# Decoder layer on 8 cores: the first out-projection's T1 weight sums made from the step's own left half and one right block

### What does this kernel compute?

```python
def _swiglu(x, w_in, w_out):
    a, u = jnp.split(x @ w_in, 2, axis=-1)
    return (jax.nn.silu(a) * u) @ w_out
...
    for i in range(DEPTH):          # DEPTH 1, D_MODEL 1024, D_FF 2816, SEQ 1024
        h = _layer_norm(ALPHA * h + 0.5 * _swiglu(h, ffn1_w_in[i], ffn1_w_out[i]), ln1_g[i], ln1_b[i])
        mix = _token_mix(h, positions, w_mix_in[i], lower_bounds[i], ...)
        h = _layer_norm(ALPHA * h + mix, ln2_g[i], ln2_b[i])
        h = _layer_norm(ALPHA * h + 0.5 * _swiglu(h, ffn2_w_in[i], ffn2_w_out[i]), ln3_g[i], ln3_b[i])
        h = h + jax.nn.sigmoid(h @ ple_w_gate[i]) * (p[i] @ ple_w_proj[i])
```

### What does the change do?

T1 of all units is made from the left half that the unit's own step loaded and from one right block. The second loads of the left blocks of units 0 to 3 are gone. The right blocks of units 0 to 3 are issued once product P3 of the last pair is done, that of unit 4 once P4 is done, and those of units 5 to 9 one behind each load of steps 7 to 11. T1 of units 0 and 1 comes behind step 4 on VectorE, of 2 and 3 behind step 5 (before: behind steps 8 to 11). The load of step 7+x now waits for T1 of unit x for all x below 11, as both use one ring place (before: for x from 4 on). Steps 7 and 8 are loaded after the store of the last pair, not ahead of it.

```diff
@@ -347,13 +347,12 @@
 
 
 
-T1_BEHIND, T1_AFTER = 8, 2
+T1_AT = {4: (0, 1), 5: (2, 3), **{x + 2: (x,) for x in range(RAW_SLOTS, K2)}}
 SUM_OPS = []
 for at in range(4, 3 * K2):
     x = at + 1 - K2
     SUM_OPS += [("T2", x)] * (0 <= x < K2) + [("T4", at - 2 * K2)] * (at >= 2 * K2) + [("T3", x)] * (0 <= x < K2)
-    SUM_OPS += [("T1", at - T1_AFTER)] * (RAW_SLOTS <= at - T1_AFTER < K2)
-    SUM_OPS += [("T1", at - T1_BEHIND)] * (0 <= at - T1_BEHIND < RAW_SLOTS)
+    SUM_OPS += [("T1", x) for x in T1_AT.get(at, ())]
 SUM_AT = {what: n + 1 for n, what in enumerate(SUM_OPS)}
 
 
@@ -426,7 +425,7 @@
 OUT_RAW_OVER = (P5, P5, P2)
 
 
-RIGHT_BLOCK_IN, BLOCKS_IN = 7, 14
+RIGHT_BLOCK_IN = RAW_RING
 
 ODD_BYTES = FORMS * HALF * F32_BYTES
 ARENA = 2 * ODD_BYTES + 8 * HALF * F32_BYTES
@@ -718,7 +717,7 @@
                     last, m = STEPS[at - RAW_RING]
                     if last == "out":
                         sp.wait_ge(tok_ready, X_SPLITS + m + 1)
-                        if RAW_SLOTS <= m < K2:
+                        if m < K2:
                             sp.wait_ge(t_made, SUM_AT["T1", m])
                 if what == "fill":
                     W.load_step(sp, at, slice(0, DM), W.dram[FILL_BASE + n, :, :])
@@ -742,12 +741,7 @@
                 W.load_step(sp, at, right, rows_of(n))
 
             def load_right_block(x):
-                sp.dma_start(weight_sum("T3", x), W.dram[out_unit(x), :, right]).then_inc(K.ring_ready[RIGHT_BLOCK_IN + x - RAW_SLOTS], 16)
-
-            def load_blocks(x):
-
-                for kind, cols in (("T1", left), ("T3", right)):
-                    sp.dma_start(weight_sum(kind, x), W.dram[out_unit(x), :, cols]).then_inc(K.ring_ready[BLOCKS_IN + x], 16)
+                sp.dma_start(weight_sum("T3", x), W.dram[out_unit(x), :, right]).then_inc(K.ring_ready[RIGHT_BLOCK_IN + x], 16)
 
             def store_t4(x):
                 sp.wait_ge(t_made, SUM_AT["T4", x])
@@ -810,23 +804,16 @@
             for at in range(RAW_SLOTS, RAW_RING):
                 made(sp, LAST_PAIR, OUT_RAW_OVER[at - RAW_SLOTS])
                 load_step(at)
-            for at in range(RAW_RING, RAW_RING + 2):
-                load_step(at)
-            store(LAST_PAIR)
+            made(sp, LAST_PAIR, P3)
+            for x in range(RAW_SLOTS):
+                load_right_block(x)
             made(sp, LAST_PAIR, P4)
             load_right_block(4)
-            for at in range(RAW_RING + 2, RAW_RING + 4):
-                load_right_block(at - 4)
+            store(LAST_PAIR)
+            for at in range(RAW_RING, len(STEPS)):
                 load_step(at)
-            load_right_block(7)
-            load_blocks(0)
-            for at in range(K2, len(STEPS)):
-                load_step(at)
-                if at < K2 + 3:
-                    load_blocks(at - K2 + 1)
-                if at == K2:
-                    load_right_block(8)
-                    load_right_block(9)
+                if at < RAW_RING + 5:
+                    load_right_block(at - 2)
                 if at == K2 + 1:
                     store_last_sums()
                     sp.wait_ge(left_stored, 16 * FT)
@@ -1198,11 +1185,8 @@
 
             def weights_sum(kind, x):
                 tile = weight_sum(kind, x)
-                if kind == "T1" and x < RAW_SLOTS:
-                    dve.wait_ge(K.ring_ready[BLOCKS_IN + x], 32)
-                    ins = dve.tensor_tensor(tile, weight_sum("T3", x), tile, ALU.subtract)
-                elif kind == "T1":
-                    dve.wait_ge(K.ring_ready[RIGHT_BLOCK_IN + x - RAW_SLOTS], 16)
+                if kind == "T1":
+                    dve.wait_ge(K.ring_ready[RIGHT_BLOCK_IN + x], 16)
                     W.arrived(dve, FIRST_UNIT + x)
                     ins = dve.tensor_tensor(tile, weight_sum("T3", x), W.raw_place(FIRST_UNIT + x)[0][:, left], ALU.subtract)
                 elif kind == "T4":
@@ -1320,10 +1304,8 @@
                     g_to_lo(STEPS[at][1])
                 if 0 <= x < K2:
                     weights_sum("T3", x)
-                if RAW_SLOTS <= at - T1_AFTER < K2:
-                    weights_sum("T1", at - T1_AFTER)
-                if 0 <= at - T1_BEHIND < RAW_SLOTS:
-                    weights_sum("T1", at - T1_BEHIND)
+                for x in T1_AT.get(at, ()):
+                    weights_sum("T1", x)
                 if at == 6:
                     last_sums()
                 if at in SIDE_AT:
@@ -2626,8 +2608,7 @@
 RING = LENT_SLOTS + RAW_SLOTS + MORE_SLOTS + TT - LENT_SLOTS
 
 
-BLOCK_USES = [(RIGHT_BLOCK_IN <= s < BLOCKS_IN) + 2 * (BLOCKS_IN <= s < BLOCKS_IN + RAW_SLOTS) for s in range(RING)]
-OUT_USES = [EARLY_USES * (s < 6) + (ring_loads(RAW_SLOTS + s, len(STEPS)) if s < MORE_OUT else 0) + BLOCK_USES[s] for s in range(RING)]
+OUT_USES = [EARLY_USES * (s < 6) + (ring_loads(RAW_SLOTS + s, len(STEPS)) if s < MORE_OUT else 0) + (RIGHT_BLOCK_IN <= s < RIGHT_BLOCK_IN + K2) for s in range(RING)]
 
 SPLIT_SLOTS = 2 * SLOTS
```

### What does the profiler show before the change?

One profiled execution on the slowest core, in us unless ns is written; L12 is line 12 of the kernel. 1 busy time (PEld: TensorE's weight loads), 2 busy tenths in 40 slices (PEclk: granted clock), 3 DMA queues, 4 the chain that ended last, 5 costly groups with the idle time before them and its releaser, 6 DMA issues.

```text
span 1321.8 us, 17535 instructions; the slowest of 8 cores (1318.6 to 1321.8 us)
## 1 busy us (share of the span) xinstructions
PE 1300.1 (98%) x6475; PEld 1081.7 (82%) x6475; DVE 767.2 (58%) x1082; ACT 573.7 (43%) x907; POOL 378.7 (29%) x277
## 2 busy tenths in 40 slices
PE   9999999999999989999989999999999999999997
PEld 7888888888888868888868897988888888877885
DVE  5965445454545578877783424325553442289996
ACT  5423333333333334446784323224532121387885
POOL 0655665466554103040124423222132000010000
PEclk9999999999999989999999999999999999999999
DMA  7243333333335989755663213213511012389993
GB/s 225 65 166 105 136 128 117 105 121 120 103 121 149 255 239 306 213 162 160 194 203 127 64 50 127 67 46 117 166 46 35 32 49 96 127 286 331 338 328 117
DMA packets 78724, 196.32 MB, mean 149 GB/s; under 512 B 9520, under 2 KB 14000, under 8 KB 78640
## 3 DMA queue, kind: packets, MB, share of 16 engines
q1 hardware_dynamic: 77200, 190.49, 45.6%
q10 hardware_dynamic: 1440, 4.72, 1.2%
HBM read 168.70 MB, written 26.48 MB: 148 GB/s over the span
## 4 chain that ended last, share of the span: by engine, by line
PE 90%; DVE 5%; DMA 1%; ACT 1%; SPq 1%; issue 1%; DVEq 0%; ACTq 0%
PE bank L1590 23%; PE bank L165 18%; PE bank L167 18%; PE bank L166 18%; PE bank L2981 2%; PE bank L2985 2%; PE bank L2982 2%; DVE hT_lo L2657 1%; PE bank L2584 1%; PE bank L2571 1%; DMA ffn_lo_raw<-in_units 1%; DVE w_lo L2657 1%; PE bank L2545 1%; DMA ffn_x<-in_xT 1%; PE bank L1994 1%
## 5 line engine op out<-in xcount | busy, mean ns | idle before, releaser
L148 DVE TENSOR_TENSOR w_lo<-w_raw,w_hi 128x1024 fp32r<-128x1024 f32 (+1 forms) x106 | 120.7, 1144 | 135.6 <-ACT w_hi L1528 117.7
L165 PE MATMUL bank<-w_hi,hT_hi 128*128 128x512 f32 x436 | 173.1, 397 | 4.9 <-DVE hT_lo L1197 4.6
L167 PE MATMUL bank<-w_hi,hT_lo 128*128 128x512 f32 x436 | 170.9, 392 | 0.0
L166 PE MATMUL bank<-w_lo,hT_hi 128*128 128x512 f32 x436 | 170.7, 391 | 0.0
L1590 PE MATMUL bank<-hT_hi,w_hi 128*128 128x512 f32 (+2 forms) x448 | 160.3, 358 | 0.0
L1590 PE MATMUL bank<-hT_lo,w_hi 128*128 128x512 f32 (+2 forms) x448 | 158.2, 353 | 0.0
L1590 PE MATMUL bank<-hT_hi,w_lo 128*128 128x512 f32 (+2 forms) x448 | 157.4, 351 | 0.0
L165 PEld LDWEIGHTS bank<-w_hi,hT_hi 128*128 128x128 f32 x436 | 82.6, 189 | 22.6 <-DVE w_lo L148 5.7
L167 PEld LDWEIGHTS bank<-w_hi,hT_lo 128*128 128x128 f32 x436 | 82.4, 189 | 17.6
L1590 PEld LDWEIGHTS bank<-hT_hi,w_hi 128*128 128x128 f32 x448 | 84.4, 188 | 15.0 <-issue 4.7
L166 PEld LDWEIGHTS bank<-w_lo,hT_hi 128*128 128x128 f32 x436 | 82.7, 190 | 16.6
(11 more groups left out here) (416 smaller groups left out, 2970.7 us busy)
## 6 DMA issues: line engine op xcount, KB each, us to landing
w_raw<-in_units SPq DMA_DIRECT2D x138, 512.0 KB, 5.1
acc<-in_units SPq DMA_DIRECT2D x36, 512.0 KB, 18.5
more_raw<-in_units SPq DMA_DIRECT2D x36, 512.0 KB, 18.3
g_rows<-ffn_tiles SPq DMA_DIRECT2D x43, 256.0 KB, 3.7
w_raw<-in_units SPq DMA_DIRECT2D x34, 256.0 KB, 7.1
s_rows<-ffn_s_tile SPq DMA_DIRECT2D x29, 256.0 KB, 2.0
w_raw<-s_rows SPq DMA_DIRECT2D x24, 256.0 KB, 4.7
w_raw<-g_rows SPq DMA_DIRECT2D x22, 256.0 KB, 6.0
```

The lines of the kernel that those rows point to most:

```text
L148: dve.tensor_tensor(self.lo[:, ring_slot(u), 0:width], tile, self.hi[:, ring_slot(u), 0:width].bitcast(F32), ALU.subtract).then_inc(self.r ...
L165: pe.matmul(out, s_hi, m_hi, start=start and x == 0, stop=False, skip_group_check=onto)
L166: pe.matmul(out, s_hi, m_lo, start=False, stop=False, skip_group_check=onto)
L167: last = pe.matmul(out, s_lo, m_hi, start=False, stop=stop and x == n - 1, skip_group_check=onto)
```

### How fast was the old version?

| | |
|---|---|
| median of 3 executions | 1429.72 us (1428.84 to 1439.36) |
| profiled execution | 1323.62 us |
| its span on the slowest core, and on all | 1321.8 us, 1318.6 to 1321.8 us |
| mean granted clock of the cores | 0.995 to 0.999 |
| busy share TensorE, weight loads, VectorE, ScalarE, GpSimd | 98%, 82%, 58%, 43%, 29% |
| chain that ended last | TensorE 90%, VectorE 5% |
| matmuls of the out-projection's step 0 | from 436.72 us, one each 0.227 us, so 12 in 2.72 us |
| VectorE, low part of the rows of step 4 | starts at 440.98 us, 0.68 us |
| last matmul of product P3 of the last pair | starts at 433.78 us |

### Did it help?

The kernel needs nearly the same time, 0.35% less.

The changed kernel took 0.9965 of the time of the kernel before, 95% interval 0.9954 to 0.9976, so some 4.6 us less: 1319.2 to 1321.3 us in six executions against 1324.5 to 1324.8 us in four. Left out are executions of both kernels in which the cores of one die showed a lower granted clock and took 58 to 115 us longer, and the 1429.72 us from which the forecast started is of that kind. The median of all eight executions of the changed kernel is 1320.0 us, so the forecast level of 1422 us was some 100 us too high; its difference can still be judged.

What follows compares the result with a forecast made beforehand. TensorE was taken to bound nearly the whole span, starving in one hole; 7.6 us less of 1429.7 gave 1422 us, 8 in 10 between 1416 and 1431. The gain might be 3 or 12 us.

Steps and rivals of the forecast that it cites:

- the time it started from: Whole kernel: the forecast took 7.6 us off 1429.7 us, giving 1422 us.
- Where the time is to be had: Out-projection, two windows after step 11 ends near 469.4 us: 43 and 14 matmuls where 46 fill one, 7.6 us lost.
- The wait that goes: VectorE standing at T1 of unit 3 for a load issued at 460.68 us, taking 11.33 us; said to go.
- no new hole appears: Steps 7, 12 and 13 land before TensorE wants them, with little to spare at step 7; no loss counted.
- The 1 MB less: Four left blocks leave the full DMA stretch; the transfers of 442 to 461 us are 1 MB fewer in all.
- The price of the tie to T1: Steps 7 and 8 wait for T1 of units 0 and 1; step 7 there by 454 us, wanted at 455.8.
- The clock: In the hole's two windows, part of the 7.6 us is lost at the granted clock of 0.68.

### Why was the prediction right in its place, and wrong in its size and in the time it started from?

The main cause of the gain is that the change no longer makes four loads, 1 MB, in a stretch where the DMA engines are near their full share (0.96 to 1.00 from 450 to 470 us in both kernels). With those four loads put back into the changed kernel, to a tile that nothing reads, the time was 1.0003 of the kernel before (0.9994 to 1.0012): the gain of 0.35% was gone. With another 1 MB left out, the right blocks of units 5 to 8, so that the result is no longer right, it was 0.995 (0.9938 to 0.9963), and the hole was closed. Whether the bytes count or the time that SyncE needs to issue the loads is open: three of the loads put back took 2.3 us of SyncE ahead of the load that TensorE waited for in the end, about half of the 5 us that came back.

- *The step that failed for the level: the time it started from.* The prediction took 7.6 us off 1429.7 us, the median of three executions, though the profiled execution of the same kernel had taken 1323.62 us. Four of five further executions took 1324.5 to 1324.8 us. So the 1422 us, and the whole range of 1416 to 1431 us, lay some 100 us above the measured 1320.0 us, whatever the change did.
- *Where the time is to be had.* The prediction said that TensorE runs without a break except for one hole at 460 to 480 us, worth 7.6 us in missing matmuls. The place was right. The size was taken at 0.217 us a matmul, from 46 in 10 us; they start every 0.227 us, so it was 7.9 us. The changed kernel misses 14 matmuls there and not 35, and those 21 are 4.8 us, near the measured 4.6 us.
- *The wait that goes.* It said that VectorE stood at T1 of unit 3 for a load of 11.33 us, and that this wait would vanish. It vanished. But the prediction read the waiter as what sets the hole, with the bytes as a second point, and the runs weigh them the other way round for the changed kernel. Moving its next waiter out of the way (T2 of unit 0 behind the low parts of step 10) left 78 matmuls in the two windows, as many as without it, and 0.9971 of the time before. One wait of 2.1 us ahead of step 10 became two of 1.1 us ahead of steps 11 and 12.
- *The step that failed for the gain: "no new hole appears".* This term was taken as zero and measured 3.2 us. The prediction followed steps 7, 12 and 13 and found room for each. It left out that T2 of unit 0 stands ahead of step 10's low parts and waits until both halves of step 11 are loaded. The second of these was issued at 452.96 us, as steps 7 to 10 and their blocks, 3 MB, all stood ahead of it in SyncE's queue from 442.95 on, and took 11.62 us. The landing times of 8 to 13 us that it reckoned with held. The issue times didn't: steps 12 and 13 were issued at 453.98 and 459.84 us and not near 452 and 456, as single issues took up to 2.01 us of SyncE in that stretch.
- *The 1 MB less.* It said that the transfers of 442 to 461 us would be 1 MB fewer. In SyncE's queue, 21 loads of 256 KB were issued in that time before and 20 after: the eight blocks of units 0 to 3 went from it, and steps 7, 8 and 9 and the right block of unit 5, all issued later than before, took seven of the eight places. Counted from 441 us it was 23 and 20. The 1 MB is gone from the whole, but at most a part of it from the stretch where the prediction took it out.
- *The price of the tie to T1.* It said that steps 7 and 8, issued near 442.5 us and no longer near 430, would be in time. They were. Yet the DMA engines moved 8 GB/s from 443 to 444 us, while the backlog was still to come. Whether this gap costs the missing 3.2 us is open: with five right blocks put into it the engines were busy (0.88 and not 0.67 of 440 to 450 us), but step 7's rows landed at 453.7 us behind them, step 12 was issued some 2 us later, and the ratio was 0.998 (0.9969 to 0.999). Loading steps 7 and 8 early, with both blocks of units 0 and 1 loaded a second time, took 0.9984 (0.9974 to 0.9993) and moved the late start to step 9. Filling the gap with the steps' own loads alone wasn't tried.
- *The clock.* Of what was lost before, 2.7 us were matmuls at 0.43 us and not 0.227 us behind a wait of 4.6 us, with a granted clock of 0.68 over 10 us. Behind the 2.0 us wait of the changed kernel the clock stayed at 1.00. Whether it does is partly luck: with the right blocks issued early, three cores fell to 0.83 behind waits that cost 2.1 to 2.4 us, and three others stayed at 1.00 behind 1.8 to 2.5 us. So a shorter hole can save more than its own length, but the wait's length alone doesn't say whether it will.

Order does count too. The kernel before with T1 of units 0 to 3 made one step later, and every load as it was, took 0.9979 of the time (0.997 to 0.9988), 2.8 us less. There, too, the next waiter stood close behind: the hole stayed ahead of step 12, now by T2 of unit 2, which waited for step 13's rows. How the 4.6 us divide between the wait that went, the four loads and the late issue of steps 7 and 8 isn't shown, since the kernel with the loads put back also issues these steps late.

### What carries over to other kernels?

When an engine waits for a load in a stretch where the DMA share is near 1, count the loads of the stretch first: here each reordering brought up the next waiter, for no gain or for 2.8 us, and the loads taken out paid. To learn which of the two it is, put the loads back without a reader, and keep apart what their bytes and what their issues cost. Count the loads of a stretch after the change anew, as those that now come later fill the room. And take the time that a forecast starts from out of the execution whose profile it reads. When a ring place is freed later, follow every sum that reads a coming step's data ahead of the present step's own, not only the steps themselves.

### What did the runs show of the hardware?

The cores of a pair did not share evenly. In the changed kernel's profile, from 440 to 460 us and from 460 to 480 us, cores 2 and 3:

```profile
core 2: us, PE busy (x) PEld busy (x) DVE busy (x) ACT busy (x) POOL busy (x), PEclk, DMA share, GB/s
440.00:460.00 20.00, 20.00 (x90) 16.54 (x89) 14.48 (x23) 6.92 (x12) 0.00 (x0) 1.00 0.81 202
460.00:480.00 20.00, 17.93 (x76) 13.67 (x75) 15.49 (x27) 8.99 (x17) 0.00 (x0) 1.00 0.89 287
core 3: us, PE busy (x) PEld busy (x) DVE busy (x) ACT busy (x) POOL busy (x), PEclk, DMA share, GB/s
440.00:460.00 20.00, 20.00 (x90) 16.55 (x89) 14.57 (x24) 7.50 (x14) 0.00 (x0) 1.00 0.90 280
460.00:480.00 20.00, 20.00 (x90) 16.55 (x89) 20.00 (x34) 10.69 (x20) 0.00 (x0) 1.00 0.86 259
```

Cores 0, 2, 5 and 6 moved 202 to 208 GB/s in the first stretch, cores 1, 3, 4 and 7 moved 266 to 281, one of each in every pair of neighbours, and the sums of the pairs lay at 472 to 486. The four slower ones had the hole and spans of 1316.6 to 1317.4 us; the others had none or a small one and spans of 1313.9 to 1314.5 us. Since the slowest core counts, the unlucky half of each pair set the time. It isn't always the same half: in all six executions near 1320 us one core of every pair took 1.8 to 5.4 us longer than the other, now the one, now the other. In the profile of the kernel before, the pairs moved 255 and 236, 253 and 246, 255 and 244, 225 and 271 GB/s in the first stretch, and three of them ended within 0.9 us of each other. Without the four right blocks of units 5 to 8 the cores moved 251 to 278 GB/s, and their spans were 1313.1 to 1314.8 us.

The Trainium skill, in "HBM Reference", section "Specifications (TRN2)", says that the two cores of a pair share the bandwidth of one memory domain. The trace fits that, in that the slow and the fast core lie in one pair each time; that the memory was what they shared is not shown here.
